# Building the triangular inverse of the first segment: sums kept in PSUM by unit-matrix products, or made by the vector engine

## The diff under test

In the first segment (`s.n == 0`) TensorE no longer multiplies the old blocks with the unit matrix; the vector engine adds the product in PSUM to the block in SBUF, and the scalar engine's copies L933 and L936 are left out. The other four segments stay as they are.

```diff
@@ scalar engine, "levels"
                             if l < 5:
                                 tl.next(S["xm_full"])
-                                act.activation(xm[:, 0:s.chunks, :], pm[:, 2, 0:s.width].rearrange("p (c n) -> p c n", n=CH),
-                                               ACT.Copy).then_inc(S["x_ready"], 1)
+                                if s.n > 0:
+                                    act.activation(xm[:, 0:s.chunks, :], pm[:, 2, 0:s.width].rearrange("p (c n) -> p c n", n=CH),
+                                                   ACT.Copy).then_inc(S["x_ready"], 1)
                             tl.next(S["xz_full"])
-                            act.activation(xt[:, 0:s.chunks, :], pm[:, 0, 0:s.width].rearrange("p (c n) -> p c n", n=CH),
-                                           ACT.Copy).then_inc(S["xt_ready"], 1)
+                            if s.n > 0:
+                                act.activation(xt[:, 0:s.chunks, :], pm[:, 0, 0:s.width].rearrange("p (c n) -> p c n", n=CH),
+                                               ACT.Copy).then_inc(S["xt_ready"], 1)
@@ TensorE, "levels"
-                            if l < 5:
+                            alone = s.n == 0
+                            if l < 5 and not alone:
                                 keep_block(2, w, xm)
                             tl.next(S["xt_ready" if l > 1 else "bon_read"])
-                            keep_block(0, w, xt)
+                            if not alone:
+                                keep_block(0, w, xt)
                             tl.next(S["z_read"])
                             if l < 5:
                                 for c in range(s.chunks):
-                                    x = per_head(2, c * CH, CH, xt[:, c, :], zs[:, c, :], False, True)
+                                    x = per_head(2, c * CH, CH, xt[:, c, :], zs[:, c, :], alone, True)
                                 x.then_inc(S["xm_full"], 1)
                             for c in range(s.chunks):
-                                x = per_head(0, c * CH, CH, zs[:, c, :], xt[:, c, :], False, True)
+                                x = per_head(0, c * CH, CH, zs[:, c, :], xt[:, c, :], alone, True)
                             x.then_inc(S["xz_full"], 1)
@@ vector engine, "levels"
                         for l in range(1, 6):
+                            for x, bank, full, ready in ((xm, 2, "xm_full", "x_ready"), (xt, 0, "xz_full", "xt_ready")):
+                                if s.n == 0 and (l < 5 or x is xt):
+                                    tl.next(S[full])
+                                    added = pm[:, bank, 0:s.width].rearrange("p (c n) -> p c n", n=CH)
+                                    tl.told(v.tensor_tensor(x[:, 0:s.chunks, :], x[:, 0:s.chunks, :], added, ALU.add), S[ready])
                             yield "level"
```

## The program it belongs to

```python
def _wkv_scan(r, w, k, v, kk, b, s0):
    def step(S, inp):
        r_t, w_t, k_t, v_t, kk_t, b_t = inp
        sa = jnp.einsum('bhvk,bhk->bhv', S, kk_t)
        S = S * w_t[:, :, None, :] - sa[..., None] * b_t[:, :, None, :] + v_t[..., None] * k_t[:, :, None, :]
        y = jnp.einsum('bhvk,bhk->bhv', S, r_t)
        return S, y
    ...
def layer(h, pos, shift_prev, s0, ck, cv):
    m, nk, nv, ns, nsh = _mixer(h, pos, shift_prev, s0, ck, cv, ...)
    h = _layer_norm(ALPHA * h + m, ln1_g[l], ln1_b[l])
    f = _peer(h, peer_wq[l], peer_subkeys[l], peer_u[l], peer_v[l])
    h = _layer_norm(ALPHA * h + f, ln2_g[l], ln2_b[l])
    return h, nk, nv, ns, nsh
```

## Baseline

| | |
|---|---|
| time, median of 3 runs (lowest to highest) | 3913.7 us (3912.79 to 3921.7) |
| profiled execution, time and span | 3916.83 us, 3914.7 us |
| busy: PE, DVE, ACT, POOL | 2814.7, 2504.0, 659.3, 2372.0 us |
| mean granted clock | 0.855 |
| L1094 (unit-matrix products), whole kernel | 360 records, 101.5 us |
| first pair of the first segment: z of level 1 begins, xz of level 5 ends | 65.72 us, 79.32 us |
| there, the three vector operations of "max", L1615 to L1617 | 69.14 to 69.96 us |
| there, the three vector operations of "probs", L1621 to L1623 | 75.78 to 76.64 us |
| second pair, level 1: L1094 for both blocks; z's copy begins; next L1089 begins | 2.07 us; 133.10; 134.99 us |

### Its profile

How to read it: one execution, slowest core, us unless ns; L and a number is a source line. 1 busy time by engine, 2 the same in 40 slices (tenths; PEclk the granted TensorE clock), 3 DMA queues, 4 the chain that set the end, 5 groups by cost and what they waited for, 6 DMA issues and landing times.

```text
span 3914.7 us, 49152 instructions
## 1 busy us (share of the span) xinstructions
PE 2814.7 (72%) x18591; PEld 1503.6 (38%) x18591; DVE 2504.0 (64%) x5849; ACT 659.3 (17%) x1879; POOL 2372.0 (61%) x2194
## 2 busy tenths in 40 slices
PE   7887447788847887868568887866556666476677
PEld 5667425545603443446124444543112222331111
DVE  3435989776895667767956767669655565673411
ACT  3331112321101223201012222100011111000000
POOL 0000356777456777775667777765667777677775
PEclk9988768899978999888789998888778877788899
DMA  3114678999889999999899999998899999999998
GB/s 129 67 44 156 243 270 316 336 392 387 331 331 365 377 382 390 381 408 352 311 355 398 400 392 359 399 383 295 336 403 399 408 398 393 392 387 386 409 401 332
DMA packets 372965, 1330.61 MB, mean 340 GB/s; under 512 B 40348, under 2 KB 75576, under 8 KB 361592
## 3 DMA queue, kind: packets, MB, share of 16 engines
q0 software_dynamic: 314576, 1145.45, 75.7%
q1 hardware_dynamic: 58152, 182.02, 12.3%
HBM read 1315.76 MB, written 11.29 MB: 339 GB/s over the span
## 4 chain that ended last, share of the span: by engine, by line
POOL 24%; DMA 16%; PE 12%; DVE 9%; issue 8%; ACT 1%; ACTq 0%; DVEq 0%
POOL ring_v L757 12%; POOL ring_u L757 12%; DMA ring_v<-in_peer_v,idx_t 10%; PE pacc L1114 6%; DMA ring_u<-in_peer_u,idx 5%; DVE ring_u L1461 2%; PE pm L1075 2%; PE pm L1089 1%; DMA ring_u<-in_peer_v,idx_t 1%; PE pm L1306 1%; DVE arena L1717 1%; DVE arena L1718 1%; DVE arena L1720 1%; PE pm L1094 1%; PE pm L1320 1%
## 5 line engine op out<-in xcount | busy, mean ns | idle before, releaser
L757 POOL DMA_INDIRECT ring_u<-in_peer_u,idx x1088 | 1204.5, 1107 | 974.5 <-DVE gates L1706 409.4
L1461 DVE CUSTOM_DVE_ANT_0 ring_u<-ring_u,h 128x1024 f32<-128x1024 f32 x1088 | 1300.9, 1225 | 609.0 <-DMA ring_u<-in_peer_u,idx 579.5
L1114 PE MATMUL pacc<-ring_v,spread_w 128*32 128x512 f32 x4128 | 1111.2, 697 | 524.5 <-DMA ring_v<-in_peer_v,idx_t 518.1
L757 POOL DMA_INDIRECT ring_v<-in_peer_v,idx_t x1032 | 1107.0, 1073 | 523.6 <-issue 281.3
L1114 PEld LDWEIGHTS pacc<-ring_v,spread_w 128*32 128x32 f32 x4128 | 181.4, 117 | 1221.2 <-DMA ring_v<-in_peer_v,idx_t 1010.9
L1075 PE MATMUL pm<-hT,wts 128*128 128x256 f32 (+2 forms) x2656 | 519.6, 354 | 11.1 <-DMA wts<-in_sets 6.4
L1075 PEld LDWEIGHTS pm<-hT,wts 128*128 128x128 f32 x2656 | 443.8, 199 | 119.8 <-issue 59.4
L1089 PE MATMUL pm<-arena 64*64 64x64 f32 (+1 forms) x6256 | 333.4, 243 | 96.4 <-DVE arena L1544 38.0
L1089 PEld LDWEIGHTS pm<-arena 64*64 64x64 f32 x6256 | 266.6, 146 | 228.9 <-issue 81.9
L1075 PE MATMUL pm<-wts,hT 128*128 128x384 f32 (+1 forms) x576 | 198.2, 499 | 6.7 <-DMA wts<-in_sets 6.7
L1075 PE MATMUL pm<-wts,mixT 128*128 128x128 f32 (+1 forms) x1152 | 145.6, 281 | 11.2 <-DVEq L543 5.5
(11 more groups left out here) (233 smaller groups left out, 2741.3 us busy)
## 6 DMA issues: line engine op xcount, KB each, us to landing
wts<-in_sets SPq DMA_DIRECT2D x82, 1536.0 KB
ring_u<-in_peer_u,idx POOLq DMA_INDIRECT x1088
ring_v<-in_peer_v,idx_t POOLq DMA_INDIRECT x1032, 7.7
wts<-in_sets SPq DMA_DIRECT2D x11, 1024.0 KB
arena<-in_subkeys SPq DMA_DIRECT2D x5, 1024.0 KB, 13.4
arena<-in_x_prompt SPq DMA_DIRECT2D x8, 512.0 KB, 10.6
out<-arena SPq DMA_DIRECT2D x64, 64.0 KB
out<-h POOLq DMA_DIRECT2D x8, 512.0 KB, 8.2
```

What stands on the lines that cost most here:

```text
L757: pool.indirect_dma_start(out=out, out_offset=None, in_=table, in_offset=bass.IndirectOffsetOnAxis(ap=index.bitcast(U32), axis=0)).then_in ...
L1114: x = pe.matmul(pacc[out, c, :], spread_w[:, blocks % 2, quad, place % EIGHTH, :], row[:, c * 512:(c + 1) * 512], start=(place == 0), stop ...
L1461: v.tensor_tensor_reduce(ring_u[:, row, :], ring_u[:, row, :], h1[:, g % 4, :], 1.0, 0.0, ALU.mult, ALU.add, dots[:, slot:slot + 1]).then_ ...
```

## Expected

The first segment's chain was taken to delay the gathers that fill the time afterwards. Per pair 1.3 - 0.9 - 1.4 is about 1 us lost, or nothing at a low clock; 1 to 4 us over four pairs: 3916 us, range 3907 to 3924.

## Timing with the edit

Change in run time: +0.66%.

The changed kernel takes 3948.38 us (median of 11 runs, 3928.67 to 3959.56) against 3921.7 us before (11 runs, 3909.75 to 3931.61). The ratio is 1.0066, with a 95% interval from 1.0047 to 1.0086: slower by about 26 us. The profiled execution took 3939.45 us, its span 3937.6 us; that of before 3916.83 and 3914.7 us.

A forecast was written before the change was run, and what follows sets the result against it.

The forecast's parts named there:

- what the first segment loses passes to the end one for one: First segment's mixer: gathers fill the time after GpSimd's first four slices, so its small win or loss reaches the end whole.
- The gain of 0.43 us a level from the missing unit products: Levels 1 to 3: from z's copy to the xm products 0.51 instead of 0.94 us, 1.3 us won a pair.
- cost what the scalar copy did: In the levels: the vector engine's addition takes as long as the scalar engine's copy, about 0.4 us.
- The loss to the attention's pieces in the vector engine's queue: Maximum waits for level 3's addition, mixing of the maps for level 5's: 0.9 and 1.4 us lost a pair.
- an unlikely case: TensorE at the low clock through levels and chunks of all four pairs: about 3935 us; over 0.3% slower, chance 0.08.
- counted the low clock as a help: Level 1 of the second pair, at a low clock: missing products win 1.4 instead of 0.4 us.
- sum of 1 to 4 us lost: Over the first segment's four pairs: gain less queue losses, under 0.1% of the time.
- some 5 us each: Cost of the low clock in each of the four pairs, over levels and chunks, if TensorE is granted it.

## Review

### Why the prediction was wrong

It forecast no change at 3916 us, with 3907 to 3924 us as its range; the kernel takes 3948.38 us, 0.66% more than before. The kernel before, 3913.7 us in the three runs that the forecast started from, has a median of 3921.7 us over eleven.

**The main cause is TensorE's clock, brought down by what the change took from it and by the gaps that the change opened.** With the unit-matrix products gone and the chain waiting for the vector engine, TensorE's granted clock in the stretch of the first segment's four pairs of heads (64 to 330 us) fell from 0.85 to 0.72. A level, one of the five doublings of the inverse, took 3.48 us at the low clock, against 2.61 us in the changed kernel's second pair, which kept the full one (z's copies at 143.75 and 146.36 us), and 2.84 us in the kernel before. The first gates, for which the first gather waits, came 24.0 us later, at 435.7 instead of 411.7 us. Thrown-away products put only into TensorE's idle time, with every addition left where it was, brought the clock back to 0.84, the first gates to 420.5 us, and the kernel from 1.0066 to 1.0031 of the time before. So some 15 of the 24 us lost in the first segment are the clock's. The other 9 us (411.7 to 420.5) are the waits in the vector engine's queue, less what the missing products win, and what low clock was left. The durations agree: the changed kernel's levels at the full clock are 1.85 us longer than the best before, 7.4 us over four pairs, and the remaining 18 of the 25.6 us that the levels and the step behind them ("chunks") lost go with the lower clock.

**That what the first segment loses passes to the end one for one: right, by the medians.** The first gates moved by nearly what the time moved: 24.0 us and 26 us for the change, 11.9 and 15 us with only the waits added (0.38% of 3922.2), 14.8 and 17 us with the unit products put back and thrown away, 9.3 and 11 us with the additions to xt one piece later, 8.8 and 12 us with thrown-away products in the idle time, 1.3 us earlier and no difference with only the unit products left out. Single executions scatter more behind the gates: with the later additions the profiled span was 30.0 us longer than before, and with the filled idle time 1.9 us shorter, at gates 9.3 and 8.8 us late.

**The gain of 0.43 us a level from the missing unit products, about 1.3 us a pair: right in size at the full clock, wrong as a sum.** With only the unit products left out, a level took 2.41 us instead of 2.84 and the first pair's levels 1.40 us less. But in three of four pairs the clock then stood low for a part of the levels (0.69 to 0.70 over them, 0.90 to 1.00 before), and the whole kernel won nothing (ratio 0.9996). In the changed kernel the vector addition gave some of it back, where the prediction had it cost what the scalar copy did: 2.61 us a level, only 0.23 us less than before. The addition starts 0.82 us after the weights of its products (144.25 to 145.07), the scalar copy before 0.73 us (70.56 to 71.29); it takes 0.42 against 0.38 us; and z's copy starts 0.82 us after the weights of z (145.54 to 146.36), before 0.74 us (71.72 to 72.46).

**The loss to the attention's pieces in the vector engine's queue, 0.9 us at the exponentials and 1.4 us at the transposition in each pair: right in mechanism, a little small.** With the old sums and copies, but the vector engine made to wait for them as the additions do, the first pair's levels took 2.67 us more (17.76 against 15.09). From z's copy of level 3 to that of level 5 it is 1.03 us more (6.70 against 5.67), from there to the transposition 1.64 us more (2.77 against 1.13). With all changes and the full clock, levels took 16.94 us against 15.09: 1.85 us lost where the prediction's terms gave about 1.

**The step that failed is that the low clock was put aside as an unlikely case, 3935 us with a chance of 8% for everything over 0.3% slower.** The prediction added chain lengths at the clock that the old trace showed, and even counted the low clock as a help (less work to do slowly). So its sum of 1 to 4 us lost holds nothing for a fall of the clock. It did name the mechanism, "with the unit products gone and more gaps", at "some 5 us each" pair, and that size was right: the traces show 4 to 5 us in the levels of three pairs (20.91, 21.43 and 21.94 us against 16.94), and 7.8 us in the chunks of all four (72.34 to 80.16 us in sum), which the change didn't touch, 21.3 us together. Added to what the queue's waits cost net of the gain, which the prediction had counted by themselves (4.3 us against the levels before), that is the 25.6 us that levels and chunks lost. The old trace gave a reason to weigh the case more: 1.13 us of each level's 2.84 were the products to be removed. It couldn't have settled it, since with these products gone alone the kernel lost nothing.

**The two causes are not additive.** Leaving the unit products out costs nothing alone (gates 410.4 against 411.7 us), but 9.2 us when the additions stand in the queue (435.7 against 426.5 us with the products put back and thrown away; their times, 1.0066 and 1.0043 of before, have overlapping intervals). Moving only the additions to xt one piece later in the queue, with no work put back for TensorE, won 14.7 of the 24.0 us, 12.7 of them in the levels: two of four pairs ran them at the full clock, in 14.9 us against 15.1 and 16.6 before. How much of that is less direct waiting and how much the clock, this run doesn't separate.

The Trainium skill says, in "TensorE: Matmul & The Clock Gate", section "What's actually happening", that the gate is set by how busy TensorE has been recently, and that throttled is its default state. The trace agrees: products whose results are thrown away raised the granted clock from 0.72 to 0.84. Under "Loop structure matters more than you think" the same page says of the vector engine copying a result out of PSUM that it "doesn't break PE warmth". It says so of a loop whose next products follow immediately. Here the next products wait in every level for an addition that reads PSUM, and with the unit products gone the clock fell at about 68 us, so the sentence can't be carried over to such a chain. The additions alone don't bring it down either: with the idle time filled they all stood in their places, at 0.84.

### What to carry to other kernels

Work on TensorE that hides behind another engine's copy may be more than free: it may be what holds the clock. So before taking it away, look at the busy time and the granted clock of just that stretch, and price the stretch, and the untouched stage behind it, at 1.2 GHz as well. When an engine gets a share in a chain that it had no part in, read its queue in order: what stood harmlessly ahead of time there now waits for the chain, and the chain for it. Where both happen at once, the loss can be more than the sum.

### What the runs showed that was not expected

The clock fell without a long idle time of TensorE. In the changed kernel's first pair its longest waits before the fall were 1.52 us (for the joins) and 0.57 us, and the kernel before had a wait of 1.51 us at the same place and kept the full clock.

Nor does the instruction stream alone settle it. The changed kernel and the one in which the additions to xt stand one piece later in the vector engine's queue give TensorE the same products in the same order; the first lost the clock at about 68 us with levels begun at 64.27 us, the other, begun at 65.33 us, kept it through the levels of its first pair, as this view of its short stretches shows (busy time, then the clock):

```profile
65.00:68.00 3.00, 1.04 (x30) 1.00 0.14 44
68.00:71.00 3.00, 2.21 (x54) 1.00 0.00 0
71.00:74.00 3.00, 2.23 (x63) 1.00 0.03 5
```

Its second and fourth pairs lost it. The two differ also in what came just ahead: from 62 to 65 us the clock was 1.00 in the changed kernel and 0.81 in the other. Which pairs fall in one execution was seen in one profile of each kernel only, and what decides it for a pair stays open.
